# Down projection finished chunk by chunk, with the last group's output turned one chunk later and its last part stored by SyncE

## The edit

Every half block but a group's first now finishes one chunk after another. In the last group the chunks are 384, 384 and 320 columns, so that each chunk holds whole token tiles; a part is turned after the next chunk's matmuls, the third part after the first chunk of the next half block. ScalarE takes the parts in that order. The last half block is stored by SyncE in three parts and the sample rows, each when its part has been copied; GpSimd stores the seven half blocks before it. The whole diff:

```diff
--- before.py
+++ after.py
@@ -48,6 +48,7 @@
 ONE_EXP = 1 << 23
 NT = 9
 CHUNKS = [(0, 364), (364, 364), (728, 360)]
+LAST_CHUNKS = [(0, 384), (384, 384), (768, 320)]
 Z_QA, Z_KA, Z_VA, Z_F = 0, W_A, 2 * W_A, 3 * W_A
 Z_QB = 3 * W_A + H_A
 Z_KB, Z_VB = Z_QB + W_B, Z_QB + 2 * W_B
@@ -420,7 +421,7 @@
              "w3_s0 w3_s1 w3h w3l oh_d ol_d mg_f mg_d ld_g0 ld_g1 gmul m_h m_l ld_xi0 ld_xi1 wo_f x1_d sq4_d sq4h sq4l "
              "ms4_f sqrt4 x2h x2l on4 ones_d up_f up_free u_free edge_d edge_o edgeT_f edgeT_e ct_a c1_d silu_d gm_d gh_d gl_free dn_f dn_free "
              "hold_pe cm_d ssq_d va_d vb_d ca_d cb2_d scd iv_d spb_d "
-             "wa_d wp_f ws_d gs_d gh2_d fp_d fp_f fs_d fi_d xp_d xs_d onb dst_a dst_m idr ms_o ms_i rt_o rt_i state_d yT_f yT_free y_o0 y_o1 pads hold_dve hold_pool dchain").split()
+             "wa_d wp_f ws_d gs_d gh2_d fp_d fp_f fs_d fi_d xp_d xs_d onb dst_a dst_m idr ms_o ms_i rt_o rt_i state_d yT_f yT_free y_o0 y_o1 y_end pads hold_dve hold_pool dchain").split()
     S = {n: sem(n) for n in names}
 
     def wait(e, name, value):
@@ -498,6 +499,9 @@
 
     block = ctx.enter_context(nc.Block())
 
+
+    yp = y_p.rearrange("o (t p) (i s c) -> i s (o p) t c", p=P, c=P, s=2)
+    ys = y_s.rearrange("o p (i s c) -> i s (o p) c", c=P, s=2)
 
     @block.sync
     def _(sp):
@@ -604,6 +608,11 @@
             base += 4
             f0 += ng
 
+        for part, (t0, t1) in enumerate(((0, 3), (3, 6), (6, 8))):
+            sp.wait_ge(S["yT_free"], 25 + part)
+            sp.dma_start(yp[3][1][:, t0:t1, :], y_tm[1][:, t0:t1, :]).then_inc(S["y_end"], 16)
+        sp.dma_start(ys[3][1], y_tm[1][0:T_S, 8, :]).then_inc(S["y_end"], 16)
+        sp.wait_ge(S["y_end"], 64)
 
     @block.gpsimd
     def _(pool):
@@ -732,15 +741,18 @@
         pool.wait_ge(S["edgeT_e"], 2)
         for x, out in enumerate((p_conv, s_conv)):
             pool.dma_start(out[0].rearrange("r (b c) -> (r b) c", c=P), edge_rows[:, x, :]).then_inc(S["edge_o"], 16)
-        yp = y_p.rearrange("o (t p) (i s c) -> i s (o p) t c", p=P, c=P, s=2)
-        ys = y_s.rearrange("o p (i s c) -> i s (o p) c", c=P, s=2)
-        with pool.Fori(0, 4) as i:
-            for s in range(2):
-                hold(pool, "yT_free", i * 6 + (3 * s + 6), "hold_pool")
-                pool.dma_start(yp[i][s], y_tm[s][:, 0:8, :]).then_inc(S[f"y_o{s}"], 16)
-                pool.dma_start(ys[i][s], y_tm[s][0:T_S, 8, :]).then_inc(S[f"y_o{s}"], 16)
+
+        def y_out(i, s):
+            hold(pool, "yT_free", i * 6 + (3 * s + 6), "hold_pool")
+            pool.dma_start(yp[i][s], y_tm[s][:, 0:8, :]).then_inc(S[f"y_o{s}"], 16)
+            pool.dma_start(ys[i][s], y_tm[s][0:T_S, 8, :]).then_inc(S[f"y_o{s}"], 16)
+
+        with pool.Fori(0, 3) as i:
+            y_out(i, 0)
+            y_out(i, 1)
+        y_out(3, 0)
         for name, value in (("lf_out", 32), ("st_v", 32 * 8), ("st_k", 32 * 8), ("edge_o", 32),
-                            ("y_o0", 128), ("y_o1", 128)):
+                            ("y_o0", 128), ("y_o1", 96)):
             pool.wait_ge(S[name], value)
 
 
@@ -1106,46 +1118,64 @@
             pe.wait_ge(S["gl_free"], f0)
             pe.wait_ge(S["up_free"], 6 * f0 + 6)
 
-            def down(i):
-                for s in range(2):
-                    pe.wait_ge(S["w3l"], i * 2 + (blk + s + 1))
-                    for c, (c0, m) in enumerate(CHUNKS):
-                        x = 3 * s + c
-                        pe.wait_ge(S["dn_free"], i * 6 + (24 * gi + x + 1))
-                        split_product(ring_d[c][:, 0:m], wsp3[s], gsp, range(ng), slice(c0, c0 + m), 0, 3 * ng - 3)
-                        if not final and isinstance(i, int) and i == 3 and c == 1:
-                            spread_peaks(psT[:, s:s + 1], s, 2 * f0 + s + 2)
-                    if final and isinstance(i, int) and s == 0:
-                        pe.wait_ge(S["edge_d"], 2 * FB)
-                        for x in range(2):
-                            pe.transpose(psT[0:4 * FB, 512 * x:512 * x + P],
-                                         edges[:, 2 * x:2 * x + 2, :].rearrange("p r b -> p (r b)"),
-                                         ident[:]).then_inc(S["edgeT_f"], 1)
-                    pe.wait_ge(S["gl_free"], f0 + 1)
-                    for c, (c0, m) in enumerate(CHUNKS):
-                        split_product(ring_d[c][:, 0:m], wsp3[s], gsp, range(ng), slice(c0, c0 + m), 3 * ng - 3
-                                      ).then_inc(S["dn_f"], 1)
-                    if final:
-                        if s == 0:
+            chunks = LAST_CHUNKS if final else CHUNKS
+
+            def turn(half, part, i, s):
+                out = (psT[:, 0:512], psT[:, 512:1024], psS[:, 0:512])[part]
+                pe.wait_ge(S["yT_free"], i * 6 + (3 * s + part + 1))
+                pe.wait_ge(S["dn_free"], i * 6 + (24 * gi + 3 * s + part + 4))
+                for j, t in enumerate(TGROUPS[part]):
+                    n = T_S if t == 8 else P
+                    r = pe.transpose(out[0:n, P * j:P * j + P], y_blk[half][:, P * t:P * t + n], ident[:])
+                r.then_inc(S["yT_f"], 1)
+
+            def down_first():
+                pe.wait_ge(S["w3l"], blk + 1)
+                for c, (c0, m) in enumerate(chunks):
+                    pe.wait_ge(S["dn_free"], 24 * gi + c + 1)
+                    split_product(ring_d[c][:, 0:m], wsp3[0], gsp, range(ng), slice(c0, c0 + m), 0, 3 * ng - 3)
+                if final:
+                    pe.wait_ge(S["edge_d"], 2 * FB)
+                    for x in range(2):
+                        pe.transpose(psT[0:4 * FB, 512 * x:512 * x + P],
+                                     edges[:, 2 * x:2 * x + 2, :].rearrange("p r b -> p (r b)"),
+                                     ident[:]).then_inc(S["edgeT_f"], 1)
+                pe.wait_ge(S["gl_free"], f0 + 1)
+                for c, (c0, m) in enumerate(chunks):
+                    split_product(ring_d[c][:, 0:m], wsp3[0], gsp, range(ng), slice(c0, c0 + m), 3 * ng - 3
+                                  ).then_inc(S["dn_f"], 1)
+
+            def down(i, s):
+                pe.wait_ge(S["w3l"], i * 2 + (blk + s + 1))
+                for c, (c0, m) in enumerate(chunks):
+                    pe.wait_ge(S["dn_free"], i * 6 + (24 * gi + 3 * s + c + 1))
+                    split_product(ring_d[c][:, 0:m], wsp3[s], gsp, range(ng), slice(c0, c0 + m)).then_inc(S["dn_f"], 1)
+                    if not final and isinstance(i, int) and i == 3 and c == 1:
+                        spread_peaks(psT[:, s:s + 1], s, 2 * f0 + s + 2)
+                    if final and c == 0:
+                        if isinstance(i, int) and i == 0:
                             pe.wait_ge(S["edgeT_e"], 2)
-                        for part, out in enumerate((psT[:, 0:512], psT[:, 512:1024], psS[:, 0:512])):
-                            x = 3 * s + part
-                            pe.wait_ge(S["yT_free"], i * 6 + (x + 1))
-                            if part == 0:
-                                pe.wait_ge(S["dn_free"], i * 6 + (24 * gi + 3 * s + 6))
-                            for j, t in enumerate(TGROUPS[part]):
-                                n = T_S if t == 8 else P
-                                r = pe.transpose(out[0:n, P * j:P * j + P], y_blk[s][:, P * t:P * t + n], ident[:])
-                            r.then_inc(S["yT_f"], 1)
-
-            down(0)
+                            turn(0, 0, 0, 0)
+                            turn(0, 1, 0, 0)
+                            turn(0, 2, 0, 0)
+                        else:
+                            turn(1 - s, 2, i + (s - 1), 1 - s)
+                    elif final:
+                        turn(s, c - 1, i, s)
+
+            down_first()
+            down(0, 1)
             if final:
                 with pe.Fori(1, 4) as i:
-                    down(i)
+                    down(i, 0)
+                    down(i, 1)
+                turn(1, 2, 3, 1)
             else:
                 with pe.Fori(1, 3) as i:
-                    down(i)
-                down(3)
+                    down(i, 0)
+                    down(i, 1)
+                down(3, 0)
+                down(3, 1)
             blk += 8
 
 
@@ -1549,8 +1579,28 @@
                     act.wait_ge(S["edgeT_f"], x + 1)
                     copy(edge_rows[:, x, :], psT[0:4 * FB, 512 * x:512 * x + P]).then_inc(S["edgeT_e"], 1)
 
+            def turned(half, part, i, s):
+                act.wait_ge(S["yT_f"], i * 6 + (3 * s + part + 1))
+                bank = (psT[:, 0:512], psT[:, 512:1024], psS[:, 0:512])[part]
+                whole = 3 if part < 2 else 2
+                r = copy(y_tm[half][:, 3 * part:3 * part + whole, :],
+                         bank[:, 0:whole * P].rearrange("p (t c) -> p t c", c=P))
+                if part == 2:
+                    r = copy(y_tm[half][0:T_S, 8, :], bank[0:T_S, 2 * P:3 * P])
+                r.then_inc(S["yT_free"], 1)
+
```

(26 more changed lines are left out.)

## The program it belongs to

```python
D_MODEL = 1024; D_FF = 2816; SEQ = 1024; DEC_SEQ = 64

def conv_ffn(x, prev_u, g_ffn, w_up, conv_w, conv_b, w_down):
    T = x.shape[1]
    u = rms_norm(x, g_ffn) @ w_up
    up = jnp.concatenate([prev_u, u], axis=1)
    c = conv_w[0] * up[:, :T] + conv_w[1] * up[:, 1:T + 1] + conv_w[2] * up[:, 2:T + 2] + conv_b
    a, b = jnp.split(c, 2, axis=-1)
    out = (jax.nn.silu(a) * b) @ w_down
    return x + out, up[:, -(CONV_W - 1):]
```

## Baseline

| | us |
|---|---|
| median of 3 runs (lowest to highest) | 1897.58 (1895.26 to 1898.16) |
| profiled execution, its own time | 1898.15 |
| its span | 1896.5 |
| PE busy | 1776.6 (94%) |
| DVE busy | 1134.5 (60%) |
| ACT busy | 777.2 (41%) |
| mean granted TensorE clock | 0.982 |

### Profiler output for the unedited kernel

One profiled execution on the slowest core, in us unless ns is written; L12 is line 12 of the kernel. 1 busy time (PEld: TensorE's weight loads), 2 busy tenths in 40 slices (PEclk: granted clock), 3 DMA queues, 4 the chain that ended last, 5 costly groups with the idle time before them and its releaser, 6 DMA issues.

```text
span 1896.5 us, 31168 instructions
## 1 busy us (share of the span) xinstructions
PE 1776.6 (94%) x12029; PEld 1312.2 (69%) x12029; DVE 1134.5 (60%) x2345; ACT 777.2 (41%) x1326; POOL 104.4 (6%) x176
## 2 busy tenths in 40 slices
PE   5989999999999999996999989999999999999997
PEld 3556666666656565654999966668976679766797
DVE  6465656656475757577664487773257753477621
ACT  5546555565555656556222244441013321132311
POOL 3110101010010000000000000000000000000011
PEclk9989999999999999997999999999999999999999
DMA  6250606051313123122432211111111111111121
GB/s 189 85 162 14 183 1 196 1 137 60 93 59 90 61 64 87 32 87 61 148 115 93 80 31 48 48 51 45 45 45 44 44 50 41 44 54 46 42 86 47
DMA packets 151099, 137.93 MB, mean 73 GB/s; under 512 B 7801, under 2 KB 133859, under 8 KB 150993
## 3 DMA queue, kind: packets, MB, share of 16 engines
q1 hardware_dynamic: 134176, 78.29, 15.2%
q0 software_dynamic: 16816, 58.18, 9.6%
HBM read 109.24 MB, written 27.21 MB: 72 GB/s over the span
## 4 chain that ended last, share of the span: by engine, by line
PE 80%; DVE 7%; ACT 6%; issue 4%; DMA 2%; POOL 0%; SPq 0%; DVEq 0%; ACTq 0%; POOLq 0%
PE bank L750 42%; PE psS L750 18%; PE psO L750 11%; PE psT L750 3%; PE psT L966 2%; DMA cum_s<-c_scr 2%; ACT sc L1387 1%; DVE sc L1876 1%; ACT pT_h L1155 1%; DVE peak_w L1618 1%; PE bank L778 1%; DMA x_tm<-in_x_prompt 1%; ACT k_tm L1155 0%; ACT w_h L1155 0%; DVE x_l L1605 0%
## 5 line engine op out<-in xcount | busy, mean ns | idle before, releaser
L750 PE MATMUL bank<-xn_hi,w_h 128*128 128x364 f16 (+1 forms) x984 | 316.0, 321 | 7.6 <-DVE xn_lo L1605 2.4
L750 PE MATMUL bank<-xn_lo,w_h 128*128 128x364 f16 (+1 forms) x984 | 315.2, 320 | 0.0
L750 PE MATMUL bank<-xn_hi,w_l 128*128 128x364 f16 (+1 forms) x984 | 314.8, 320 | 0.0
L750 PE MATMUL psS<-x_h,wf_l 128*128 128x364 f16 (+1 forms) x528 | 167.5, 317 | 0.0
L750 PE MATMUL psS<-x_h,wf_h 128*128 128x364 f16 (+1 forms) x528 | 167.5, 317 | 0.0
L750 PE MATMUL psS<-x_l,wf_h 128*128 128x364 f16 (+1 forms) x528 | 167.5, 317 | 0.0
L1523 ACT ACTIVATE ct<-u,vecs 128x1090 f32<-128x1090 f32 x44 | 57.1, 1297 | 259.0 <-DVE u L2100 233.5
L750 PEld LDWEIGHTS bank<-xn_hi,w_h 128*128 128x128 f16 x984 | 97.1, 99 | 70.9 <-issue 9.1
L750 PEld LDWEIGHTS bank<-xn_hi,w_l 128*128 128x128 f16 x984 | 97.2, 99 | 56.7 <-issue 1.8
L750 PEld LDWEIGHTS bank<-xn_lo,w_h 128*128 128x128 f16 x984 | 97.2, 99 | 49.4 <-issue 1.7
L1605 DVE SCALAR_TENSOR_TENSOR pT_l<-psT,pT_h 128x1024 f16<-128x1024 f32 (+8 forms) x72 | 54.4, 756 | 117.8 <-ACT pT_h L1155 117.7
(11 more groups left out here) (371 smaller groups left out, 4199.9 us busy)
## 6 DMA issues: line engine op xcount, KB each, us to landing
wraw<-in_w_up SPq DMA_DIRECT2D x44, 512.0 KB, 3.9
wraw<-in_w_in SPq DMA_DIRECT2D x41, 512.0 KB, 7.7
gate<-gate_scr POOLq DMA_DIRECT2D x16, 544.0 KB, 4.5
wraw<-in_w_down SPq DMA_DIRECT2D x16, 448.0 KB, 3.9
cum_s<-c_scr POOLq DMA_DIRECT2D x8, 544.0 KB, 8.4
x_scr<-xT POOLq DMA_DIRECT2D x8, 544.0 KB, 7.8
sqq<-rt_scr SPq DMA_DIRECT2D x16, 272.0 KB, 4.5
sqk<-rt_scr SPq DMA_DIRECT2D x16, 272.0 KB, 5.6
```

The source lines that it names most:

```text
L750: return pe.matmul(out, w, x, start=first, stop=last, **kw)
```

## On the chip

| | before | after |
|---|---|---|
| median, us (lowest to highest, runs) | 1896.42 (1892.85 to 1898.16, 6) | 1878.78 (1876.12 to 1882.61, 6) |
| profiled execution, its own time, us | 1898.15 | 1880.2 |
| its span, us | 1896.5 | 1878.5 |

The account below looks back on a forecast made before the run. TensorE was taken to set the pace where the change acts. 5.1 us from the boundary waits plus 4 us from the tail less 1.9 us for switches and uneven chunks, about 7.5 us, gave 1890.0 us, range 1885.5 to 1894.0.

Parts of the forecast that it names:

- The tail: From the last matmul's start to the end: last store issued 2.5 us sooner, landing about 1.5 us sooner, 4 us gained.
- The earlier issue and the landing: Last store issued 2.1 us after last matmul starts, 2.5 us less; 160 KB, not 544, lands about 1.5 us sooner.
- The half-block boundary: Last down projection: TensorE's 0.73 us wait for VectorE's residual add goes at seven half-block ends, 5.1 us off.
- the way to a slower kernel: Last down projection: all 24 insertions stall TensorE 0.73 us each, 17.5 us; ends at 1909 us, slower chance 0.03.
- the switches: Last down projection: two more switches between matmuls and turns per half block, about 0.1 us each, cost 1.4 us.
- The uneven chunks: Last group's 384, 384 and 320 columns: up to 3 us lost if weight loads pace short chunk; 0.5 us taken.
- The first two groups: The FFN's first two groups show no wait for the residual add, so running their chunks one by one moves nothing.

## Looking back

### Why the forecast was right in direction and less than half of the size

The forecast was 1890.0 us, 7.6 us less than the 1897.58 us that it started from (its terms, 5.1 + 4 - 1.9, give 7.2 us); measured were 1878.78 us, 17.6 us less. The main cause of the gain is two things of about equal size: the last group's matmuls no longer wait for the residual add (6.7 us), and the end of the program no longer waits for GpSimd's store and for GpSimd's drain behind it (7.7 us with all that belongs to the tail). Both were sized at about half, 3.2 and 4 us. Of the 10.8 us that lie between the forecast's terms and the 18.0 us less of the profiled executions, 3.7 us are in this tail, 3.5 us in the last group, 1.4 us in the first two groups and 2.2 us ahead of all that the change touches.

- **The tail: mis-sized, 7.7 us and not 4.** The tail is the time from the last matmul's start to the end. Forecast were 2.5 us by an earlier issue of the last store and 1.5 us by a sooner landing. Both came, a little smaller: the issue 2.0 us sooner (2.52 and not 4.55 us after the last matmul's start), the landing 1.4 us sooner (1.9 and not 3.3 us after the issue). The step that failed was to stop at the landing. Between the last store's landing at about 1892.0 us and the end at 1896.5 us nothing stood in the busy rows, and the forecast took no account of that stretch. It is GpSimd's drain, 4.07 us, which begins when GpSimd's last wait is over. After the change GpSimd's last wait is over at 1872.6 us, its drain is hidden under the last work of the other engines, and from the last landing to the end it takes 0.3 in place of 4.6 us. The drain goes with GpSimd's last wait and not with its own store: when GpSimd was made to wait for SyncE's store, which it had not issued, the tail rose by 4.02 us with a drain of 3.90 us behind the wait. When SyncE's store was put alone into the kernel before, whole, the tail fell from 12.41 to 6.92 us: 4.1 us by the drain, 1.2 us by the sooner issue and 0.2 us by the landing.
- **What the closing drains took.** The Trainium skill, "VectorE: DVE Perf Modes", section "The DRAIN you can't avoid", says that the drains which the runtime puts at the start and end of a program are a constant of about 12 ns on all five engines. SyncE's closing drain agrees, 12 to 13 ns, but GpSimd's took 3,902 to 4,066 ns in each of the six traces, and TensorE's, VectorE's and ScalarE's 530 to 767 ns in the two traces of before and after. The profile puts these records down to the line of the kernel that closes its program, so they may not be the runtime's; for them the measurement decides.
- **The earlier issue and the landing: near in size, other reasons in part.** The forecast had the issue come earlier because two of three parts are turned by then. With the chunks changed and GpSimd storing everything it came 0.8 us earlier; the other 1.2 us came with SyncE's issue: put alone into the kernel before, SyncE's store was issued that much sooner after the last copy, some of which may be the loop from which GpSimd issues. The 32 KB landed 1.9 us after their issue from SyncE, behind 128 KB. Behind 512 KB they took 3.1 us from SyncE and 3.3 us from GpSimd, so the smaller load ahead of them gave 1.2 us and the issuer 0.2 us. The Trainium skill, "DMA: Bandwidth & Descriptors", section "Issuing engine by pattern", gives simple stores to SyncE as generally faster; the traces agree, 3.3 us against 3.9 us to the landing of the last 512 KB.
- **The half-block boundary: right mechanism, 6.7 us and not 3.2.** Forecast were 7 waits of 0.73 us, 5.1 us, less 1.9 us for more switches and uneven chunks; the way to a slower kernel was that each insertion stalls 0.73 us. Two terms were mis-sized. The wait is 0.90 us from start to start (1860.52 - 1859.46 less a matmul step of 0.165); the 0.73 us are counted from the modelled end of a pipelined matmul, which lies behind the time at which the next could have started. And the switches, put at 1.4 us, cost nothing extra: waiting, turning and switching took 1.94 us of a half block before and 1.0 us after, in three insertions. 7 x 0.94 = 6.6 us, and 6.72 us were measured. This leaves out one more insertion in the last half block, 0.33 us more, and the pace of the matmuls, by an estimate 0.7 us less. No insertion stalled before the last matmul: a turn starts one matmul step, 0.14 to 0.18 us, after the matmul before it.
- **The uneven chunks: cost nothing, where 0.5 us were forecast.** The fear was that the short chunk would be paced by weight loads. Its matmuls start every 0.147 us and those of 384 columns every 0.173 us, against 0.166 and 0.165 us for 364 and 360: 0.493 us for the three, 0.497 us before. Over the last group's 168 such triples that is about 0.7 us less, an estimate from these steps; no run changed the chunk widths alone.
- **The first two groups: wrong, 1.4 us and not 0.** The forecast said that no such wait is there, but the waits that it went by were those from 1690 us on, and these two down projections end at 1389 and 1631 us. The last three adds of a down projection came in a row when all three chunks ended together, and the next up projection waited for the third: 1.30 us after the first group and 1.41 us after the second. Chunk by chunk only one add is left behind the last matmul, and both waits fell to 0.90 us. With the old order put back in these two groups alone they took 97.50 and 85.76 us again, against 96.86 and 84.98 us. The other 0.22 us of each group lies between the first and the last matmul of the down projection; what takes them wasn't traced.
- **What the parts make together.** The chunks alone, with GpSimd storing everything, took 8.9 us off the three down projections and the tail; SyncE's store alone 5.3 us, which is 5.5 us off the tail and 0.2 us lost elsewhere. The sum, 14.2 us, leaves 1.5 us of the 15.8 us by which those stretches shrank. The reading is that only with the parts turned early can the store be cut so that 160 KB are left at the end, and that the sooner landing of the 32 KB, 1.9 in place of 3.1 us, is most of it; the cut store wasn't tried by itself.
- **What isn't put down to the change.** Ahead of the first down projection, which the change doesn't touch, the two profiled executions differ by another 2.2 us; that stretch differed by up to 5.7 us between the six executions, and by as much among the four built on the changed kernel, so the 2.2 us count as chance.

### What to carry to other kernels

Follow the end of a program down to the last record, past the last busy row: what an engine does after its last wait is part of the time, and an engine with a slow ending should finish early and leave the last store to another. When a producer's chunks end together, the consumer's work on all but one of them stands behind the end; finish them one after another, and use each a chunk later. Count a wait from start to start of the pipelined instructions, and look for waits in every stretch that an edit touches.

### What the runs showed of the hardware

GpSimd's drain at the end took 4,066 ns in the two traces in which GpSimd's own store came last, and 3,902 ns in the four others, in one of them with GpSimd's own last issue 9 us past. On SyncE the same record took 12 to 13 ns. Behind the copy that it waited for, SyncE, with fixed addresses, began to issue a store after 0.02 us and the next one 0.44 us later; GpSimd, in a loop, began after 0.76 us, and the next one came 0.90 us later. And three turns of 128 x 128 between two chunks of fp32r matmuls cost 0.33 us beyond the matmul steps, no more each than when nine were done in one go, 1.0 us.
